# Splitting x's first columns into four parts, casting positions on GpSimd, and taking the cosine's quarter turn as the sine's bias

## The chip, the cores and the metric

One Trainium2 chip, all 8 cores. The time is device microseconds of the slowest core, the median of repeated runs. The cores work apart from each other: each makes 128 of the 1024 output tokens and recomputes from x what it needs of earlier tokens. A core has TensorE (PE) for matmuls, VectorE (DVE), ScalarE (ACT) and GpSimd (POOL) for elementwise work, and SyncE (SP), whose queue issues nearly all DMAs. The engines run their own instruction lists in order and meet only at semaphores.

## The reference

```python
h = rms_norm(x, g_pre_mix)
z = h @ w_in                       # q_r, k_r, v_r, gate, c_q, c_kv, k_pe
inv_freq = ROPE_BASE ** (-arange(0, d, 2) / d)
ang = pos[..., None] * inv_freq
cos, sin = jnp.cos(ang), jnp.sin(ang)
k_r = [k1 * cos - k2 * sin, k2 * cos + k1 * sin]       # the same for q_r, k_pe and part of q_m
... retention, attention, w_o, feed-forward, per-layer embedding
```

The block is a hybrid decoder layer of width 1024 over 1024 tokens, float32. What this case touches is its first stage: `x @ w_in` for the key, value and latent columns of all tokens, and the tables of sines and cosines for the rotation of the keys. Positions are int32 and reach 5119, so the angles need a careful reduction to the range of the sine.

## The kernel before, in words

**First stage.** The 1184 columns (keys 512, values 512, latents 160) are computed for eight tiles of 128 tokens. To keep float32 accuracy each operand is split into a high part (rounded to the fast format) and a low part (the rest), and three products are summed: high with high, x low with w high, x high with w low (`PASSES`). The weight comes in eight slices `k` of 128 features (`raw(k)`, 596 KB each). Of each slice ACT makes the high part (`split_w` of ACT, line 771), then DVE the low part in two halves (`split_w` of DVE, line 1082). Tiles 0 and 1 run together, slice by slice as the weight arrives (`first_tiles`, 144 matmuls of line 1526). Their x comes in parts by features, `FIRST_PARTS`: slices 0 and 1, slices 2 and 3, slices 4 to 7, each part for both tiles (`first_slots`). ACT makes the high part (line 777), GpSimd the low part (line 717). Tiles 2 to 7 then run one at a time, 72 matmuls each (`slots` of the tensor program).

**What tile 2 waits for.** Its x must be split by DVE (`split_x`, line 1087), and tile 0's results must have left PSUM: by DVE's rotation products (`key_products`, line 1141) and by ACT's copies of latents and values (`latents`, lines 802 to 808, the last being `v_rows`). `key_products(0)` and ACT's queue both stand behind the sine table: ACT runs, in this order, `square_x(0)`, `square_x(1)` (line 789, they need x in rows), `split_x(2)` (line 784), `sines(0)` (lines 823 and 824), a copy of the identity (line 848) and `latents(0)`.

**The angles.** DVE computes them in `ANGLE_STEPS` = 18 dependent steps (`angle_step`): two casts of the positions, a product with the frequencies, then two rounds of taking whole turns off, a clamp, an absolute value, and a subtraction of a quarter turn, since cos a = sin(pi/2 - |a|). The steps are written between DVE's low parts of the weight: `FIRST_ANGLES = KD - ANGLE_STEPS // 3`, so the three steps of each slice begin at slice 2 and end at slice 7. A second set of 18 steps, for the core's own columns, follows in tiles 0 and 1.

**SP's queue.** DMAs are issued in written order. `slots(t)` brings x of tile t into `x_raw`, which holds tile 0's first columns until then; so `slots(2)` waits for GpSimd's last low part of the first columns: `sp.wait_ge(s.x_first_lo, 2 * len(FIRST_PARTS))`. Behind it in the queue stand `rows(1)` (x of tile 1 in rows, which ACT squares), the core's own x, the gains, the tables and `rows(2)`. Two transfers into one `x_row` slot are ordered by ACT's squares.

## Time and profile before

| | us |
|---|---|
| median of 3 runs | 353.61 (353.03 to 353.74) |
| the profiled execution | 352.93 |
| its span on the slowest core (core 3) | 351.4 |
| spans of the eight cores | 348.9 to 351.4 |
| PE busy on core 3 | 339.4 (97%) |
| DVE, ACT, POOL busy | 216.0, 157.3, 68.2 |

The span is from the first to the last instruction of the slowest core; the time adds 1.5 us to it. PE is busy nearly all the time, so what counts is where it stands still, and whether it is delayed as a whole. The page's chain of work that ended last gives PE 83%, and in the first 5% of the span also the weight's transfers and DVE's angle steps.

### The profile page before, as it was taken

The page shows a single profiled execution, that of the slowest core. Times are in us where ns is not written, and L with a number is a line of the kernel's source. Part 1 is how long each engine was busy: PE and PEld are TensorE (multiplying, and loading weights), DVE is VectorE, ACT ScalarE, POOL GpSimd, SP SyncE. Part 2 cuts the span into 40 slices and gives each one's busy share as a digit, 9 for nine tenths or more (in the row PEclk, how much of TensorE's full clock was granted, in tenths as well). Part 3 has the DMA queues.
Part 4 walks back from the last instruction along what each step waited for, and adds up shares of the span by engine and source line. Part 5 has one row for each costly group of instructions (what it writes and reads, how often), then busy time and mean ns, then how long its engine had stood idle before and what let it go on. Part 6 is the DMA issues. An engine that isn't in the chain of part 4 may idle for free.

```text
span 351.4 us, 7410 instructions; the slowest of 8 cores (348.9 to 351.4 us)
## 1 busy us (share of the span) xinstructions
PE 339.4 (97%) x2414; PEld 309.7 (88%) x2414; DVE 216.0 (61%) x474; ACT 157.3 (45%) x328; POOL 68.2 (19%) x105
## 2 busy tenths in 40 slices
PE   6999999999999999999999999999999999999892
PEld 6899889899899999978879997999999999999692
DVE  0699894447313245875658035488876766786864
ACT  3565822423402233853565115455544434464653
POOL 2232675516324170022212000000000000000003
PEclk9899999999999999999999999999999999999898
DMA  6998699332000099980000069999999999995001
GB/s 160 298 336 300 182 323 337 120 119 99 25 0 0 9 292 332 335 309 2 0 4 2 0 214 291 354 278 315 320 330 315 328 313 314 315 323 188 2 1 60
DMA packets 20057, 68.92 MB, mean 196 GB/s; under 512 B 2226, under 2 KB 3634, under 8 KB 20020
## 3 DMA queue, kind: packets, MB, share of 16 engines
q1 hardware_dynamic: 19444, 67.58, 59.7%
q10 hardware_dynamic: 576, 0.87, 0.9%
q8 instruction: 20, 0.33, 0.4%
q14 instruction: 17, 0.14, 0.2%
HBM read 67.92 MB, written 0.52 MB: 195 GB/s over the span
## 4 chain that ended last, share of the span: by engine, by line
PE 83%; issue 5%; DVE 5%; DMA 3%; ACT 2%; SPq 1%; DVEq 0%; POOLq 0%; POOL 0%; ACTq 0%
PE banks L1609 27%; PE banks L1526 22%; PE banks L1905 9%; PE banks L1812 4%; PE banks L1794 3%; PE banks L1938 3%; DMA w_raw<-in_w_kvl 3%; PE banks L1767 3%; PE banks L1779 2%; PE banks L1583 1%; PE banks L1761 1%; PE banks L1883 1%; PE banks L1687 1%; PE banks L1667 1%; DVE rope_cos L1119 1%
## 5 line engine op out<-in xcount | busy, mean ns | idle before, releaser
L1609 PEld LDWEIGHTS banks<-h_own,unit_slot 128*128 128x128 f32 x864 | 100.8, 190 | 2.2 <-issue 0.5
L1609 PE MATMUL banks<-h_own,unit_slot 128*128 128x130 f32 x864 | 101.9, 275 | 0.2
L1526 PE MATMUL banks<-w_kvl,x_part 128*128 128x336 f32 (+1 forms) x504 | 94.1, 346 | 1.6 <-ACT w_kvl L771 1.5
L1526 PEld LDWEIGHTS banks<-w_kvl,x_part 128*128 128x128 f32 x504 | 84.1, 190 | 10.3 <-issue 2.5
L1023 ACT ACTIVATE conv_acc<-up_normed,gains 128x128 f32<-128x128 f32 x44 | 19.3, 487 | 27.3 <-DVE up_normed L1411 27.2
L1905 PE MATMUL banks<-part,ffn_inner 128*128 128x512 f32 x88 | 27.8, 405 | 0.0
L1424 DVE SCALAR_TENSOR_TENSOR conv_acc<-up_normed,gains,conv_acc 128x128 f32<-128x128 f32 x88 | 25.1, 346 | 1.4 <-ACT conv_acc L1023 1.4
L1141 DVE SCALAR_TENSOR_TENSOR rope_products<-banks,rstd_x,rope_cos 128x512 f32<-128x512 f32 x8 | 6.0, 750 | 31.8 <-PE banks L1526 31.4
L802 ACT ACTIVATE lat_raw<-banks,rstd_x 128x160 f32<-128x160 f32 x8 | 3.1, 393 | 48.3 <-PE banks L1526 48.3
L753 POOL TENSOR_TENSOR rstd_row<-total_row,neghalf 128x1 f32<-128x1 f32 x2 | 1.1, 552 | 113.1 <-DVE total_row L1458 113.1
L1082 DVE SCALAR_TENSOR_TENSOR w_kvl<-w_raw,w_kvl 128x592 fp32r<-128x592 f32 x16 | 14.6, 926 | 11.8 <-ACT w_kvl L771 11.8
L744 POOL TENSOR_SCALAR probs<-probs,inverse 128x1024 f32<-128x1024 f32 (+1 forms) x9 | 10.0, 1117 | 52.8 <-DVE inverse L1334 52.8
L1014 ACT ACTIVATE part<-unit_slot 128x1024 fp32r<-128x1024 f32 x18 | 18.6, 1043 | 0.0
L1905 PEld LDWEIGHTS banks<-part,ffn_inner 128*128 128x128 f32 x88 | 15.9, 188 | 2.7
L1030 ACT ACTIVATE gelu<-conv_acc 128x128 f32<-128x128 f32 x22 | 6.8, 310 | 22.5 <-DVE conv_acc L1424 22.5
L1905 PE MATMUL banks<-part_rows,ffn_inner 128*128 128x512 f32 x44 | 16.1, 407 | 0.0
L1415 DVE TENSOR_TENSOR part<-unit_slot,part 128x1024 fp32r<-128x1024 f32 x13 | 15.8, 1217 | 0.0
L1340 DVE TENSOR_TENSOR probs_T<-banks,probs_T 128x512 fp32r<-128x512 f32 x16 | 10.3, 684 | 9.0 <-ACT probs_T L948 9.0
L1411 DVE TENSOR_TENSOR up_normed<-banks,norm_own 128x260 f32<-128x260 f32 x22 | 9.4, 426 | 10.4 <-PE banks L1609 10.2
L1812 PE MATMUL banks<-mix,unit_slot 128*128 128x130 f32 x128 | 15.3, 276 | 0.0
L1812 PEld LDWEIGHTS banks<-mix,unit_slot 128*128 128x128 f32 x128 | 14.7, 190 | 0.2 <-issue 0.2
L1415 DVE TENSOR_TENSOR part<-unit_slot,part_rows 128x1024 fp32r<-128x1024 f32 x12 | 14.5, 1216 | 0.1
(235 smaller groups left out, 554.0 us busy)
## 6 DMA issues: line engine op xcount, KB each, us to landing
unit_slot<-in_units SPq DMA_DIRECT2D x98, 512.0 KB, 7.1
w_raw<-in_w_kvl SPq DMA_DIRECT2D x7, 596.0 KB, 12.4
x_row<-in_x_rows SPq DMA_DIRECT2D x8, 512.0 KB, 7.5
x_raw<-in_x_turned SPq DMA_DIRECT2D x6, 512.0 KB, 6.2
row_gains<-in_row_gains SPq DMA_DIRECT2D x2, 512.0 KB
mask_raw<-in_masks SPq DMA_DIRECT2D x1, 640.0 KB, 6.9
consts<-in_consts SPq DMA_DIRECT2D x1, 582.0 KB, 10.1
x_own<-in_x_own SPq DMA_DIRECT2D x1, 520.0 KB, 9.9
```

The costliest lines, as they stand in the source:

```text
L1014: act.activation(m.parts[0][i % PARTS], m.slots[u % RING], ACT.Copy).then_inc(s.part_hi, 1)
L1023: act.activation(m.acc[:, j % 2, i, :], m.up[:, j % 2, i, HALO:OWN], ACT.Identity, scale=m.gains[:, C_TAP2 + c:C_TAP2 + c + 1], bias=m.gai ...
L1082: dve.scalar_tensor_tensor(m.w[1][:, k, cols], m.w_raw[:, k, cols], m.w_in[:, k, 0:1], m.w[0][:, k, cols].bitcast(F32), ALU.mult, ALU.subt ...
L1415: dve.tensor_tensor(m.parts[1][i % PARTS], m.slots[MOVING[i] % RING], m.parts[0][i % PARTS].bitcast(F32), ALU.subtract).then_inc(s.part_lo, 1)
L1424: return dve.scalar_tensor_tensor(acc, z[:, i, HALO - back:OWN - back], m.gains[:, tap + c:tap + c + 1], acc, ALU.mult, ALU.add)
L1526: last = pe.matmul(out, m.x[xi][t][:, k, :], m.w[wi][:, k, a:b], start=(k == 0 and xi + wi == 0), stop=(k == KD - 1 and (xi, wi) == end))
L1609: last = pe.matmul(out, w[:, k, :], acts[:, k, :], start=(k == 0), stop=(k == KD - 1))
L1767: last = pe.matmul(out, lat[a], m.lat_T[b][:, cols], start=False, stop=(a == 1))
L1794: last = pe.matmul(ps[:, 6, 0:2 * P], m.lat_parts[a][:, t, :], m.prob_T[b][:, t, :, :], start=(t == 0 and a + b == 0), stop=(t == TILES - ...
L1812: return pe.matmul(ps[:, MIX_BANKS[b // 2], (b % 2) * OWN:(b % 2 + 1) * OWN], w[:, k * P:(k + 1) * P], m.mix[:, k, :], start=(k == 0 and b ...
L1905: last = pe.matmul(ps[:, 4 + c, :], m.f[a][:, j % F_SLOTS, :], column_half(m.parts[b][j % PARTS], c), start=(j == 0 and a + b == 0), stop= ...
L1938: return pe.matmul(gate_bank(ps, q), m.x2_T[a][:, k, :], column_block(m.parts[b][(FF_TILES + k) % PARTS], q), start=False, stop=(k == KD - ...
```

## The change

Four things are changed.

1. `FIRST_PARTS` has four parts: the last, slices 4 to 7, becomes (4, 6) and (6, 8). SP issues (4, 6) where the old part stood, and (6, 8) behind `raw(5)`. ACT and GpSimd split four parts per tile instead of three, in pieces of 256 columns where the last was 512.
2. The two casts of the positions run on GpSimd, behind its second part. The first real angle step on DVE waits for them.
3. The quarter turn is no longer subtracted by DVE: ACT's sine takes it as a bias, a column of constants that GpSimd fills at the start, and ACT waits for one fill more. The table has 15 steps on DVE and the own columns 16 (a product that was done twice is dropped as well).
4. `FIRST_ANGLES` becomes 8 - 15 // 3 = 3: the steps begin one slice later and still end at slice 7.

Two semaphores are dropped: the variance matmuls count on the one of the means, and the halves of the first score's maximum on DVE's own. Neither moves an instruction.

```diff
-FIRST_PARTS = ((0, 2), (2, 4), (4, KD))
+FIRST_PARTS = ((0, 2), (2, 4), (4, 6), (6, KD))
...
-ANGLE_STEPS = 18
-FIRST_ANGLES = KD - ANGLE_STEPS // 3
+POSITIONS = 2
+TABLE_STEPS = 15
+OWN_STEPS = 17
+FIRST_ANGLES = KD - TABLE_STEPS // 3
...
-    for k in range(4, KD):
-        raw(k)
+    raw(4)
+    raw(5)
+    first_slots(3)
+    raw(6)
+    raw(7)
     rows(0)
...
+    pool.memset(m.quarter_turn, float(np.pi / 2)).then_inc(s.filled, 1)
...
+        if part == 1:
+
+            pool.wait_ge(s.consts_in, 16)
+            pool.tensor_copy(m.pos_rows_f, m.pos_rows).then_inc(s.angle_step, 1)
+            pool.wait_ge(s.angle_step, 1)
+            pool.tensor_copy(m.pos_own_f, m.pos_own).then_inc(s.angle_step, 1)
...
-        act.wait_ge(s.angle_step, (1 + own_columns) * ANGLE_STEPS)
+        act.wait_ge(s.angle_step, POSITIONS + TABLE_STEPS + own_columns * (OWN_STEPS - 1))
...
-        act.activation(m.cos[:, cols], m.cos[:, cols], ACT.Sin, scale=-1.0).then_inc(s.trig, 1)
+        act.activation(m.cos[:, cols], m.cos[:, cols], ACT.Sin, scale=-1.0, bias=m.quarter_turn[:, 0:1]).then_inc(s.trig, 1)
...
-    act.wait_ge(s.filled, 2)
+    act.wait_ge(s.filled, 3)
...
-        if k in (1, 3):
+        if k in (1, 3, 5):
             split_first((k + 1) // 2)
...
-            ins = dve.tensor_scalar(a[:, cols], a[:, cols], -float(np.pi / 2), None, ALU.add)
```

DVE's list in the first stage, from slice 2 on. `w_kvl_49` is the weight's low part, `rope_cos` and `rope_sin` hold the angles while they are computed. Before:

```order
L1104 CAST pos_rows_f<-consts 128x8
L1082 SCALAR_TENSOR_TENSOR w_kvl_49<-w_raw,w_kvl_48 128x592
L1106 CAST pos_own_f<-consts 128x130
L1108 TENSOR_TENSOR rope_cos<-pos_rows_f,consts 128x384
L1082 SCALAR_TENSOR_TENSOR w_kvl_49<-w_raw,w_kvl_48 128x592
L1115 TENSOR_SCALAR rope_sin<-rope_cos 128x384
L1082 SCALAR_TENSOR_TENSOR w_kvl_49<-w_raw,w_kvl_48 128x592
L1117 TENSOR_SCALAR rope_sin<-rope_sin 128x384
```

And now, from slice 2's low parts (the last two of the x7) to the end of slice 3:

```order
L1092 SCALAR_TENSOR_TENSOR w_kvl_49<-w_raw,w_kvl_48 128x592 x7
L1113 TENSOR_TENSOR rope_cos<-pos_rows_f,consts 128x384
L1092 SCALAR_TENSOR_TENSOR w_kvl_49<-w_raw,w_kvl_48 128x592
L1120 TENSOR_SCALAR rope_sin<-rope_cos 128x384
L1122 TENSOR_SCALAR rope_sin<-rope_sin 128x384
```

The casts are gone, and the product with the frequencies has moved from slice 2 to slice 3.

The end of that list before, from slice 7's first low part to the split of tile 2's x:

```order
L1082 SCALAR_TENSOR_TENSOR w_kvl_49<-w_raw,w_kvl_48 128x592
L1121 TENSOR_SCALAR rope_sin<-rope_cos 128x384
L1082 SCALAR_TENSOR_TENSOR w_kvl_49<-w_raw,w_kvl_48 128x592
L1123 SCALAR_TENSOR_TENSOR rope_cos<-rope_sin 128x384
L1125 TENSOR_SCALAR rope_cos<-rope_cos 128x384
L1087 TENSOR_TENSOR x_third_54<-x_raw,x_third_53 128x1024
```

And now:

```order
L1092 SCALAR_TENSOR_TENSOR w_kvl_49<-w_raw,w_kvl_48 128x592
L1124 SCALAR_TENSOR_TENSOR rope_cos<-rope_sin,rope_cos 128x384
L1092 SCALAR_TENSOR_TENSOR w_kvl_49<-w_raw,w_kvl_48 128x592
L1126 TENSOR_SCALAR rope_sin<-rope_cos 128x384
L1128 SCALAR_TENSOR_TENSOR rope_cos<-rope_sin 128x384
L1097 TENSOR_TENSOR x_third_54<-x_raw,x_third_53 128x1024
```

From slice 3 to here DVE has ten low parts and fifteen steps in both kernels.

SP's queue from the weight's third slice on, before and then now:

```order
L609 DMA w_raw<-in_w_kvl 128x1192
L615 DMA x_raw<-in_x_turned 128x512
L615 DMA x_second<-in_x_turned 128x512
L609 DMA w_raw<-in_w_kvl 128x1192 x4
L627 DMA x_row<-in_x_rows 128x1024
L622 DMA x_raw<-in_x_turned 128x1024
L627 DMA x_row<-in_x_rows 128x1024
```

```order
L609 DMA w_raw<-in_w_kvl 128x1192
L615 DMA x_raw<-in_x_turned 128x256
L615 DMA x_second<-in_x_turned 128x256
L609 DMA w_raw<-in_w_kvl 128x1192 x2
L615 DMA x_raw<-in_x_turned 128x256
L615 DMA x_second<-in_x_turned 128x256
L609 DMA w_raw<-in_w_kvl 128x1192 x2
L627 DMA x_row<-in_x_rows 128x1024
L622 DMA x_raw<-in_x_turned 128x1024
L627 DMA x_row<-in_x_rows 128x1024
```

Half of the old part (256 KB) stands behind slices 4 and 5 of the weight.

## Rows read from the trace of the kernel before

**Rows 1.** All cores: span, and mean granted TensorE clock.

```profile
core 1: 351.2 us, clock 0.985
core 3: 351.4 us, clock 0.986
core 6: 351.2 us, clock 0.985
```

**Rows 2.** PE's timeline, cores 3, 1, 6: start, us, engine, line, operation, [idle before].

```profile
8.36 28.25 PE L1526 MATMUL banks<-w_kvl,x_part 128*128 128x512 f32 x144 [1.49 <-ACT w_kvl L771]
37.26 2.93 PE L1526 MATMUL banks<-w_kvl,x_third 128*128 128x512 f32 x15 [0.65 <-ACT v_rows L808]
...
9.48 27.77 PE L1526 MATMUL banks<-w_kvl,x_part 128*128 128x512 f32 x144 [2.83 <-ACT w_kvl L771]
37.25 2.93 PE L1526 MATMUL banks<-w_kvl,x_third 128*128 128x512 f32 x15
...
37.33 2.93 PE L1526 MATMUL banks<-w_kvl,x_third 128*128 128x512 f32 x15 [0.41 <-ACT v_rows L808]
```

**Rows 3.** Stretches of core 3, busy by engine, granted clock, DMA share, GB/s.

```profile
10.00:15.00 5.00, 5.00 (x21) 4.51 (x20) 2.89 (x4) 3.25 (x4) 2.28 (x2) 0.66 0.96 304
240.00:280.00 40.00, 40.00 (x308) 37.91 (x307) 30.62 (x82) 19.53 (x38) 0.00 (x0) 1.00 1.00 321
```

**Rows 4.** DVE's timeline on core 3.

```profile
17.07 0.56 DVE L1108 TENSOR_TENSOR rope_cos<-pos_rows_f,consts 128x384 f32<-128x384 f32 x1
17.93 0.83 DVE L1082 SCALAR_TENSOR_TENSOR w_kvl<-w_raw,w_kvl 128x592 fp32r<-128x592 f32 x1 [0.30 <-ACT w_kvl L771]
18.68 1.46 DVE L1115 TENSOR_SCALAR rope_sin<-rope_cos 128x384 f32<-128x384 f32 x1
20.06 1.87 DVE L1082 SCALAR_TENSOR_TENSOR w_kvl<-w_raw,w_kvl 128x592 fp32r<-128x592 f32 x1
26.63 0.35 DVE L1115 TENSOR_SCALAR rope_sin<-rope_cos 128x384 f32<-128x384 f32 x1
34.11 0.36 DVE L1125 TENSOR_SCALAR rope_cos<-rope_cos 128x384 f32<-128x384 f32 x1
```

**Rows 5.** ACT's timeline on core 3.

```profile
22.04 1.29 ACT L771 ACTIVATE w_kvl<-w_raw 128x1184 fp32r<-128x1184 f32 x1 [0.71 <-DMA w_raw<-in_w_kvl]
30.27 1.06 ACT L789 ACTIVATE x_row<-x_row 128x1024 f32<-128x1024 f32 x1 [1.50 <-DMA x_row<-in_x_rows]
31.33 1.04 ACT L784 ACTIVATE x_third<-x_raw 128x1024 fp32r<-128x1024 f32 x1
34.56 0.52 ACT L823 ACTIVATE rope_sin<-rope_sin 128x384 f32<-128x384 f32 x1 [2.19 <-DVE rope_cos L1125]
34.99 0.51 ACT L824 ACTIVATE rope_cos<-rope_cos 128x384 f32<-128x384 f32 x1
36.65 0.41 ACT L808 ACTIVATE v_rows<-banks,rstd_x 128x176 f32<-128x176 f32 x1
```

**Rows 6.** POOL's timeline on core 3.

```profile
6.79 0.72 POOL L717 TENSOR_TENSOR x_part<-x_raw,x_part 128x256 fp32r<-128x256 f32 x1 [5.27 <-ACT x_part L777]
13.49 1.27 POOL L717 TENSOR_TENSOR x_part<-x_second,x_part 128x256 fp32r<-128x256 f32 x1
18.49 1.43 POOL L717 TENSOR_TENSOR x_part<-x_raw,x_part 128x512 fp32r<-128x512 f32 x1 [3.73 <-ACT x_part L777]
19.88 1.42 POOL L717 TENSOR_TENSOR x_part<-x_second,x_part 128x512 fp32r<-128x512 f32 x1
127.46 1.25 POOL L736 CAST masks<-mask_raw 128x1280 fp32r<-128x1280 f32 x1
```

**Rows 7.** SP's queue on core 3.

```profile
21.38 0.33 SPq L622 DMA_DIRECT2D x_raw<-in_x_turned  x1
21.75 0.68 SPq L627 DMA_DIRECT2D x_row<-in_x_rows  x1
36.10 0.38 SPq L627 DMA_DIRECT2D x_row<-in_x_rows  x1
```

**Rows 8.** ACT on core 3: the square of tile 3's row.

```profile
42.70 1.06 ACT L789 ACTIVATE x_row<-x_row 128x1024 f32<-128x1024 f32 x1 [0.71 <-DMA x_row<-in_x_rows]
```

**Rows 9.** ACT on core 4: its square of tile 1's row.

```profile
31.92 1.06 ACT L789 ACTIVATE x_row<-x_row 128x1024 f32<-128x1024 f32 x1 [2.18 <-DMA x_row<-in_x_rows]
```

More of the change, by code:

```diff
@@ L258, in place @@
     m.ones = sb("ones", P)
-    m.neghalf, m.eps = sb("neghalf", 1), sb("eps", 1)
+    m.neghalf, m.eps, m.quarter_turn = sb("neghalf", 1), sb("eps", 1), sb("quarter_turn", 1)
     m.pos_rows = m.consts[:, K_POS_ROWS:K_POS_ROWS + TILES].bitcast(I32)
@@ L469, in place @@
     s.o_sq = sem("o_sq")
-    s.var_done = sem("var_done")
     s.var_read = sem("var_read")
@@ L477, in place @@
     s.score_half = sem("score_half")
-    s.top_half = sem("top_half")
     s.exp_half = sem("exp_half")
@@ L1092, in angle_step @@
     def angle_step(n):
-        nth, n = n, n % ANGLE_STEPS
-        cols = slice(0, ANG_ROWS) if nth < ANGLE_STEPS else slice(ANG_ROWS, ANGLES)
-        if nth == 0:
+        nth = n + POSITIONS
+        n, cols = (n + 2, slice(0, ANG_ROWS)) if n < TABLE_STEPS else (n - TABLE_STEPS + 1, slice(ANG_ROWS, ANGLES))
+        dve.wait_ge(s.angle_step, nth)
+        if nth == POSITIONS:
             dve.wait_ge(s.consts_in, 16)
-        else:
-            dve.wait_ge(s.angle_step, nth)
         step, unit = (n - 3) % 6, (4096.0, 1.0)[(n - 3) // 6] if 3 <= n < 15 else None
         magic, pi_below = 1.5 * 2.0 ** 23, 3.1415925
-        if nth == 0:
-            ins = dve.tensor_copy(m.pos_rows_f, m.pos_rows)
-        elif nth == 1:
-            ins = dve.tensor_copy(m.pos_own_f, m.pos_own)
-        elif nth == 2:
+        if nth == POSITIONS:
             ins = dve.tensor_tensor(a[:, cols].rearrange("p (t f) -> p t f", t=TILES), m.pos_rows_f.unsqueeze(2).broadcast_to([P, TILES, NFREQ]),
@@ L1121, in angle_step @@
             ins = dve.tensor_scalar(whole[:, cols], a[:, cols], pi_below, -pi_below, ALU.min, ALU.max)
-        elif n == 16:
+        else:
             ins = dve.scalar_tensor_tensor(a[:, cols], whole[:, cols], -1.0, whole[:, cols], ALU.mult, ALU.max)
-        else:
-            ins = dve.tensor_scalar(a[:, cols], a[:, cols], -float(np.pi / 2), None, ALU.add)
         ins.then_inc(s.angle_step, 1)
@@ L1210, in vector_program @@
         if t in (0, 1):
-            for n in range(ANGLE_STEPS + t * ANGLE_STEPS // 2, ANGLE_STEPS + (t + 1) * ANGLE_STEPS // 2):
+            for n in range(TABLE_STEPS + 8 * t, TABLE_STEPS + 8 * (t + 1)):
                 angle_step(n)
@@ L1284, in variance @@
         pairs = slice(2 * half, 2 * half + 2)
-        dve.wait_ge(s.var_done, half + 1)
+        dve.wait_ge(s.mean_done, 2 + half + 1)
         dve.tensor_scalar(m.o_sq[:, pairs, :], halves(ps[:, 7, :]), 1.0, EPS, ALU.mult, ALU.add).then_inc(s.var_read, 1)
@@ L1318, in top @@
             dve.wait_ge(s.score_half, 1)
-            dve.tensor_reduce(m.half_top[:, 0:1], ps[:, 0, :], AX, ALU.max, negate=True).then_inc(s.top_half, 1)
+            own(dve.tensor_reduce(m.half_top[:, 0:1], ps[:, 0, :], AX, ALU.max, negate=True))
             dve.wait_ge(s.score_done, 1)
-            dve.tensor_reduce(m.half_top[:, 1:2], ps[:, 1, :], AX, ALU.max, negate=True).then_inc(s.top_half, 1)
-            dve.wait_ge(s.top_half, 2)
+            own(dve.tensor_reduce(m.half_top[:, 1:2], ps[:, 1, :], AX, ALU.max, negate=True))
             dve.tensor_tensor(m.neg_top[:, 0:1], m.half_top[:, 0:1], m.half_top[:, 1:2], ALU.min).then_inc(s.top_ready, 1)
@@ L1721, in variance_o @@
             pe.wait_ge(s.var_read, 1)
-        head_mean(half, m.o_sq, s.var_done)
+        head_mean(half, m.o_sq, s.mean_done)
     uk = take(U_UK)
```

## The prediction

> **What bounds the kernel now.** I read the cores first, then PE's timeline in the first 40 us on several cores, then the lists of DVE, ACT, POOL and SP in the same stretch, and last the stretches behind it. The reader is to see three things.
>
> First, the slowest cores are three that lie close together, 1, 3 and 6, at 351.2 to 351.4 us [rows 1]. A gain has to reach all of them.
>
> Second, from tile 2 on PE is full: between 240 and 280 us it is busy 40.00 of 40.00 at full clock [rows 3]. On core 3 tile 2 starts at 37.26 and the span ends at 351.4, 314.1 later; on core 1 it is 37.25 and 351.2, 313.95 later [rows 1, 2]. So what the change does to the time is what it does to the start of tile 2, passed on one to one, and nothing later in the program is moved by it.
>
> Third, what sets that start. On core 3 the 144 matmuls of tiles 0 and 1 run from 8.36 to 36.61, and PE then stands still for 0.65 us, until ACT's `v_rows` is out at 36.65 + 0.41 = 37.06 [rows 2, 5]. ACT is there so late because its sine waited 2.19 us for DVE's last angle step, which ends at 34.11 + 0.36 = 34.47 [rows 4, 5]. From 34.47 to 37.26 it is 2.79 us of fixed work. Before that end DVE has no idle time back to slice 3's first low part at 17.93, whose input comes from ACT and a weight transfer. The bound is thus a chain on DVE, 16.54 us long, from w high of slice 3 to the last step. But PE itself is close behind: the gap is 0.65 us on core 3, 0.41 on core 6, and on core 1 there is none, its matmuls run into tile 2 without a break [rows 2]. These cores have lost time earlier, at half clock: the granted clock is 0.66 over 10 to 15 us on core 3, a mixture of 2.4 and 1.2 GHz, behind a wait of 1.49 us for the first weight [rows 2, 3]. Nothing that the change moves lies before that wait except one small fill, so I leave it as it is.
>
> **The change part by part.**
>
> *Three steps fewer on DVE.* Two casts and the quarter turn leave DVE's list. This looks like a shorter chain and is not. The casts and the product with the frequencies ran in slice 2, where DVE then waited 0.30 us for slice 3 anyway [rows 4]. Now the steps begin at slice 3. From 17.93 on there are ten low parts and fifteen steps, as before; the only difference is that the product (0.56) is inside the stretch and the quarter turn (0.36) is not [rows 4]. That is 0.56 - 0.36 = +0.20, less what overlaps at the ends: I take +0.17. The freed time in slice 2 becomes waiting. It would be a gain only if slice 3's weight came earlier, and no transfer ahead of it is changed.
>
> *The casts on GpSimd.* They run behind the part that ends at 13.49 + 1.27 = 14.76, and GpSimd's next work came 3.73 us later, at 18.49 [rows 6]. The trace has no cast of this size there. From below a cast costs nothing visible, from above the cast of 128x1280 at 1.25 us [rows 6] twice, 2.5 us, for 8 and 130 columns; even that ends at 17.3, before slice 3's first step on DVE. I take 0. Were the cover gone, DVE's first step would wait by the excess.
>
> *Four parts instead of three.* Bytes are the same, and half of the old part moves behind slices 4 and 5 of the weight. 256 KB at some 320 GB/s [rows 3] is 0.8 us: these two slices land 0.8 us earlier, the later ones when they did. DVE never waited for them (its stretch has no idle), so the gain there is 0. ACT has four short copies for two longer ones, in time in which it waits for DMA (0.71 before slice 5 [rows 5]): 0.
>
> *GpSimd against DVE.* In the stretch that bounds, GpSimd's two low parts of 1.43 and 1.42 us met two DVE instructions. One step took 1.46 where the same form takes 0.35 alone, and a low part took 1.87 instead of 0.83 [rows 4, 6]: DVE lost 1.11 + 1.04 = 2.15 us to them. It also goes the other way, 1.27 for a GpSimd piece that takes 0.72 alone [rows 6]. Now there are four pieces of 0.72, two near 18.3 and two near 23, all beside a busy DVE. Before, each piece cost DVE its length less about 0.35; by that four cost 4 x 0.37 = 1.5. If each costs its full length it is 2.9. The floor is 0. I take the middle of the two near ones, 2.2, which is +0.05 against 2.15. Ends for the range: -2.15 (capped by PE, below) and +0.75.
>
> The Trainium skill, page "SBUF — State Buffer", section "Who interferes with whom", says that DVE with two SBUF inputs or in a two-port mode and GpSimd share one port pair, held for a whole instruction, while the other fully blocks. By that rule four shorter locks cost in sum what two long ones do, up to 2.9 if each meets a fresh DVE instruction; the trace agrees with blocking, 1.46 against 0.35.
>
> *The bias.* The cosine's activation stands on the chain (34.99 and then the copies up to 37.06) [rows 5]. Its price with a column as bias is not in the trace. The nearest rows: 1184 wide with a column as scale takes 1.29, 1024 wide without one 1.04; at 1.04/1024 per column the difference explains 0.16 of 0.25, so the operand costs about 0.1 [rows 5]. Below, it is 0. I take +0.1.
> The page "ScalarE: Activation LUTs" of the Trainium skill, section "What ACT_TABLE_LOAD costs", gives about 93 ns for each such pointer operand, a rule that speaks against this edit; by it the sum below would be the same.
>
> *A later transfer.* `slots(2)` waits for GpSimd's last piece of the first columns, and now this is the part that comes behind slice 5. Slice 5's high part started at 22.04; 0.8 earlier and 1.29 long it ends at 22.5 [rows 5]; two copies of x end at 22.9 and 23.3, and GpSimd's two pieces, each 0.72 to 1.27, end near 25.2 [rows 6]. The issue moves from 21.38 to about 25.3 [rows 7]. Behind it wait `rows(1)`, the own x, the gains, the tables and `rows(2)`. `rows(1)` is what counts: it was issued at 21.75 and landed at 30.27, behind a full queue [rows 5, 7]. Issued at 25.7 it may still land near 30.3 to 31, as slices 6, 7 and `rows(0)` stand ahead of it. ACT needs 31.33 - 30.27 + 1.04 = 2.10 us from landing to its sine, which starts at 34.56 [rows 5], so landing may slip to 32.4. I take 0.
>
> *The dropped semaphores, the own columns' steps, the fill.* The steps lie beside tiles 2 and 3, where PE is full; the fill is 0.1 us ahead of an ACT that idles. 0.
>
> **Sum.** +0.17 + 0.05 + 0.1 = +0.3 us at the start of tile 2, on core 3 from 37.26 to about 37.6. Against the profiled execution's own 352.93 that is 353.2; this execution was 0.68 below the median of 353.61, so I forecast the median at 353.9. Smaller than about 0.7 us (0.2%) is what a measurement of this kernel can't tell from no change.
>
> **Rivals.**
>
> *A. The DVE chain does get shorter, by less locking or an earlier start.* For it: 2.15 us of locking are in the chain, and it is not sure that short pieces block as long ones do. Against it as a gain: PE is right behind. Core 3 can win 0.65, core 6 0.41, core 1 nothing [rows 2]; the slowest core would be core 1 at 351.2, so 0.2 us: 353.4. For more than 0.7 us tiles 0 and 1 would also have to run without their half clock on all cores, which took about (1 - 0.66) x 5 = 1.7 us on core 3 [rows 3]. Both together give up to 353.6 - 1.5 = 352.1.
>
> *B. `rows(1)` comes late (slower).* Place: ACT's second square before the sine. `rows(3)`, issued with a nearly empty queue, took 36.10 to 42.70, 6.6 us; `rows(1)` before took 8.5 us [rows 5, 7, 8]. From 25.7 these land at 32.3 and 34.2. The point from which it decides is 32.4. With 6.6 us nothing is lost, with 8.5 us ACT's sine starts at 36.3 instead of 34.56, +1.75 us; the middle is +0.8. Core 4 shows this path at work already: its row landed at 31.92 [rows 9], so by the same 2.10 its sine could not start before 34.02. Time: 354.4 to 355.4. Against it: the 8.5 us were waiting behind bytes that are fewer now.
>
> *C. The lock costs its full length (slower).* Four pieces each meet a fresh DVE instruction: +0.75 + 0.17 + 0.1 = +1.0, 354.6. It also delays the last low parts of the weight, which PE's last matmuls of tiles 0 and 1 read; DVE's list puts the final one about 1 us before the last step (0.35 + 0.56 and the hand-over), so PE would be held by no more than that.
>
> **How the numbers follow.** Forecast, start of tile 2 within -0.2 to +0.7 us: 0.64. A with both conditions, beyond -0.7: 0.13. B and C beyond +0.7: 0.23. The forecast's own range is 353.4 to 354.3. The 8 in 10 range leaves out half of A's far end and the upper half of B: 352.8 to 354.8. Faster by over 0.2% 0.13, within 0.2% 0.64, slower 0.23.
>
> **What would show it.** On core 3 DVE's first low part of slice 3 should still start near 17.9 and its last angle step end between 34.0 and 35.2, with four stretched instructions near 18 to 20 and 23 to 25 instead of two. DVE should show idle time of about 1 us before slice 3. `slots(2)` should be issued near 25, and ACT's second square start before 32.4. ACT's cosine should take 0.6. If PE's gap before tile 2 is gone on all cores and the time is down by 0.7 us or more, the step that fails is that nothing before the first weight is moved, or that PE stands close behind. If ACT's sine starts right behind its `split_x(2)`, it was B.

## The result, and the profile after

The changed kernel takes 354.05 us (median; 353.02 to 355.87, 22 runs) beside 353.28 for the kernel before (352.48 to 354.19, 22 runs). The ratio is 1.0022, 95% interval 1.0013 to 1.0032: slower by about 0.8 us, where +0.3 was forecast. The profiled execution took 353.64.

All eight cores of the changed kernel, from the view of the cores (span, mean granted clock), to set beside [rows 1]:

```profile
core 0: 350.4 us, clock 0.985
core 1: 352.1 us, clock 0.981
core 2: 351.7 us, clock 0.988
core 3: 351.1 us, clock 0.985
core 4: 349.8 us, clock 0.990
core 5: 350.1 us, clock 0.991
core 6: 350.6 us, clock 0.983
core 7: 351.5 us, clock 0.990
```

One execution moves by a microsecond from core to core. So two steadier numbers are used below. One is the mean span over all cores and all undisturbed executions: 350.93 for the changed kernel (standard error 0.06), 350.51, 350.38 and 350.41 for the kernel before in three sets of runs, so +0.5. The other is read from the profiled run of each kernel: how long after DVE's first low part of slice 3 tile 2 starts on PE. In the kernel before that is 19.31 to 19.33 on seven cores and 19.51 on core 4, mean 19.34. In the changed kernel it is 19.79 to 20.50, mean 20.01.

DVE's timeline on core 1, the slowest of the changed kernel (start, us, engine, line, operation, idle before and who ended it), to set beside [rows 4]; L1092 is the low part of the weight, L1113 the product with the frequencies, the other lines are angle steps:

```profile
18.06 0.83 DVE L1092 SCALAR_TENSOR_TENSOR w_kvl<-w_raw,w_kvl 128x592 fp32r<-128x592 f32 x1 [0.94 <-ACT w_kvl L781]
18.81 1.10 DVE L1113 TENSOR_TENSOR rope_cos<-pos_rows_f,consts 128x384 f32<-128x384 f32 x1
19.83 1.32 DVE L1092 SCALAR_TENSOR_TENSOR w_kvl<-w_raw,w_kvl 128x592 fp32r<-128x592 f32 x1
...
23.76 2.12 DVE L1124 SCALAR_TENSOR_TENSOR rope_cos<-rope_sin,rope_cos 128x384 f32<-128x384 f32 x2
...
30.45 0.55 DVE L1124 SCALAR_TENSOR_TENSOR rope_cos<-rope_sin,rope_cos 128x384 f32<-128x384 f32 x1
31.50 0.56 DVE L1124 SCALAR_TENSOR_TENSOR rope_cos<-rope_sin,rope_cos 128x384 f32<-128x384 f32 x1 [0.51 <-DVE rope_cos L1124]
31.98 0.83 DVE L1092 SCALAR_TENSOR_TENSOR w_kvl<-w_raw,w_kvl 128x592 fp32r<-128x592 f32 x1
...
34.41 0.56 DVE L1128 SCALAR_TENSOR_TENSOR rope_cos<-rope_sin 128x384 f32<-128x384 f32 x1
```

Four things are to be seen. Slice 3 starts where it did on this core (18.06, 17.92 before), behind 0.94 us of idle time. The chain to the last step's end is 34.97 - 18.06 = 16.91, 0.38 more than the 16.53 of this core before. The stretched instructions are four: 1.10, 1.32 and a pair of steps of 2.12 that takes 1.22 alone, in all (1.10 - 0.56) + (1.32 - 0.83) + (2.12 - 1.22) = 1.93 us, less than the 2.15 before. And there is a gap that the kernel before does not have: 0.51 us idle between two steps that follow each other in slice 6. It stands at that instruction on all eight cores, always 0.51, though core 2 reaches it at 32.42 and core 0 at 29.81. On cores 3 and 4 the chain is longer still, 17.28 and 17.61: there DVE also waited 0.28 and 0.61 us for the high part of slice 4, since ACT had waited 2.19 and 2.48 us for its transfer. In the profiled runs below such a wait stands in kernels with four parts only, on 5 of 64 cores, and on none of 48 with three.

ACT and SP on the same core, to set beside [rows 5, 7]:

```profile
32.71 1.07 ACT L799 ACTIVATE x_row<-x_row 128x1024 f32<-128x1024 f32 x1 [4.25 <-DMA x_row<-in_x_rows]
33.76 1.05 ACT L794 ACTIVATE x_third<-x_raw 128x1024 fp32r<-128x1024 f32 x1
35.06 0.53 ACT L833 ACTIVATE rope_sin<-rope_sin 128x384 f32<-128x384 f32 x1 [0.25 <-DVE rope_cos L1128]
35.49 0.60 ACT L834 ACTIVATE rope_cos<-rope_cos,quarter_turn 128x384 f32<-128x384 f32 x1
...
25.54 0.33 SPq L622 DMA_DIRECT2D x_raw<-in_x_turned  x1
25.91 0.43 SPq L627 DMA_DIRECT2D x_row<-in_x_rows  x1
```

The cosine takes 0.60 (0.51 before). Row 1 of x, issued at 25.91, is there at 32.71, 6.8 us later, and the sine waited only 0.25 us for DVE: the row is nearly the later of the two. By core its square starts between 29.39 and 32.71. On core 5 (32.38) the row binds, and not by the sine: ACT's split of tile 2's x stands behind the square, DVE's split waits 0.30 us for it, and PE then waits for DVE's rotation products.

### The profile page after: what moved, and what is told of

It reads as the page before. It is cut to its first block, busy times and chain, and to the rows that moved or that the text cites. A ratio compares the mean times of both kernels' runs of the same rounds, so it can differ in the third digit from the quotient of the medians.

```text
span 352.1 us, 7421 instructions; the slowest of 8 cores (349.8 to 352.1 us)
## 1 busy us (share of the span) xinstructions
PE 338.9 (96%) x2414; PEld 309.5 (88%) x2414; DVE 213.5 (61%) x469; ACT 157.4 (45%) x330; POOL 70.3 (20%) x110
## 4 chain that ended last, share of the span: by engine, by line
PE 85%; issue 4%; DVE 3%; DMA 3%; ACT 2%; SPq 1%; DVEq 0%; POOLq 0%; POOL 0%; ACTq 0%
PE banks L1611 28%; PE banks L1528 22%; PE banks L1907 8%; PE banks L1814 4%; PE banks L1769 4%; PE banks L1796 3%; DMA w_raw<-in_w_kvl 3%; PE banks L1940 3%; PE banks L1781 2%; PE banks L1763 1%; DVE rope_cos L1124 1%; PE banks L1585 1%; PE banks L1885 1%; PE banks L1689 1%; PE banks L1669 1%
## 5 line engine op out<-in xcount | busy, mean ns | idle before, releaser
L1528 PEld LDWEIGHTS banks<-w_kvl,x_part 128*128 128x128 f32 x504 | 85.0, 192 | 11.4 <-issue 3.6
L1092 DVE SCALAR_TENSOR_TENSOR w_kvl<-w_raw,w_kvl 128x592 fp32r<-128x592 f32 x16 | 14.0, 889 | 12.8 <-ACT w_kvl L781 12.8
```

The source lines that it names most:

```text
L1092: dve.scalar_tensor_tensor(m.w[1][:, k, cols], m.w_raw[:, k, cols], m.w_in[:, k, 0:1], m.w[0][:, k, cols].bitcast(F32), ALU.mult, ALU.subt ...
L1528: last = pe.matmul(out, m.x[xi][t][:, k, :], m.w[wi][:, k, a:b], start=(k == 0 and xi + wi == 0), stop=(k == KD - 1 and (xi, wi) == end))
```

## The experiments

Each was run beside the kernel before on the same chip. The table has, for each, the ratio; the mean core span less that of the kernel before in the same job; the chain (first low part of slice 3 to the last angle step, as most cores have it); the start of tile 2 behind that low part, mean of eight cores, less 19.34; and a number at the scores, near 147 us, which is explained below. The last three are from one profiled run each, and on a core where PE was late by itself tile 2 starts late whatever the chain: core 2 of the parts alone (21.21) and one core each of e3, e6, e8 and e12 (20.4 to 20.8) put 0.1 to 0.25 us into that column. The differences of mean spans have a standard error of 0.09 to 0.14 us.

| kernel | ratio (95%) | span | chain | tile 2 | scores |
|---|---|---|---|---|---|
| before | 1 | 0 | 16.52 | 0 | 0 |
| changed | 1.0022 (1.0013 to 1.0032) | +0.5 | 16.90 to 17.61 | +0.66 | -0.10 |
| parts alone | 1.0024 (1.0009 to 1.0039) | +0.46 | 16.44 | +0.44 | +0.26 |
| angles alone | 1.0018 (1.0005 to 1.0030) | +0.55 | 17.14 | +0.80 | -0.10 |
| changed, row first | 1.0011 (1.0002 to 1.0021) | +0.49 | 16.9 | +0.50 | -0.10 |
| before, row first | 1.0007 (0.9994 to 1.0019) | +0.12 | 16.52 | -0.03 | -0.01 |
| changed, row first, 1 more on DVE | 1.0009 (0.9999 to 1.0019) | +0.13 | 16.50 | +0.29 | -0.10 |
| changed, row first, 10 more | 1.0018 (1.0007 to 1.0028) | +0.78 | 16.91 | +0.61 | +0.25 |
| changed, 1 more | 1.0020 (1.0005 to 1.0034) | +0.35 | 16.50 | +0.35 | -0.10 |
| before, 15 more | 1.0010 (0.9998 to 1.0022) | +0.05 | 16.92 | +0.38 | -0.26 |
| bias alone | 1.0009 (0.9994 to 1.0024) | +0.04 | 16.05 | -0.17 | +0.13 |
| parts, row first | 1.0020 (1.0005 to 1.0035) | +0.22 | 16.24 to 16.45 | -0.02 | +0.27 |
| parts, row first, bias | 1.0010 (0.9994 to 1.0026) | +0.09 | 15.84 | -0.26 | +0.26 |
| steps from slice 2 | 1.0002 (0.9987 to 1.0017) | -0.06 | 14.03 | -0.26 | -0.10 |

### The two halves of the change

**e2_parts_only**: the kernel before with the four parts and the merged semaphores.

```diff
-FIRST_PARTS = ((0, 2), (2, 4), (4, KD))
+FIRST_PARTS = ((0, 2), (2, 4), (4, 6), (6, KD))
```

> The kernel before with only the four parts (their transfers, copies and GpSimd pieces) and the two semaphores merged; the 18 angle steps are those of before. Late-row theory: slower than before by most of the 0.77 us, some 0.4 to 0.7 us, with rows(1) landing up to 32.7 us. Chain theory: within 0.1 us of before, as no step is moved; GpSimd's four short pieces cost DVE 1.5 to 2.9 us where two long ones cost 2.15.

It is slower by 0.24%. The chain is 0.08 shorter (16.44), so the four short locks do not hurt. But on cores 1, 3 and 6 tile 2 starts 0.7 to 1.0 us later than where the chain puts it. ACT and DVE on core 6:

```profile
31.55 1.06 ACT L790 ACTIVATE x_row<-x_row 128x1024 f32<-128x1024 f32 x1 [2.71 <-DMA x_row<-in_x_rows]
32.60 1.05 ACT L785 ACTIVATE x_third<-x_raw 128x1024 fp32r<-128x1024 f32 x1
33.55 0.51 ACT L824 ACTIVATE rope_sin<-rope_sin 128x384 f32<-128x384 f32 x1
...
32.66 0.36 DVE L1126 TENSOR_SCALAR rope_cos<-rope_cos 128x384 f32<-128x384 f32 x1
33.75 1.23 DVE L1088 TENSOR_TENSOR x_third<-x_raw,x_third 128x1024 fp32r<-128x1024 f32 x1 [0.73 <-ACT x_third L785]
```

DVE's last step ends at 33.02 and the sine could start at 33.11; it starts at 33.55, right behind the split, without a wait. That is rival B's signature. DVE's split waits 0.73 us for ACT as well, a second way from the late row to PE. Core 2 is another matter: PE runs into tile 2 without a break there, and its 21.21 makes over half of the +0.44.

**e3_angles_only**: the changed kernel with three parts.

> The changed kernel with three parts again: casts on GpSimd, quarter turn as bias, steps from slice 3. Chain theory: +0.3 us against before (353.6), and on each core tile 2 starts 0.3 us later counted from DVE's first low part of slice 3. Late-row theory: no change against before, since slots(2) is issued at 21.4 us again; from the chain it takes at most the 0.3.

Slower by 0.18% with the row in time on every core: by the mean span the angles alone cost as much as the whole, which is more than the +0.3 us of either expectation. The two long locks are there as before (1.65 and 1.85 against 0.56 and 0.83: 2.11 us), and the chain is 17.14. Of these +0.62, 0.41 is the gap of 0.52 us, which stands on all eight cores here too (two steps in a row normally have 0.10 between them). The rest, +0.21, is the product in the stretch and the quarter turn out of it.

**e7_bias_only**: the kernel before, with the quarter turn as the bias and nothing else.

```diff
-ANGLE_STEPS = 18
+ANGLE_STEPS = 17
...
-        act.activation(m.cos[:, cols], m.cos[:, cols], ACT.Sin, scale=-1.0).then_inc(s.trig, 1)
+        act.activation(m.cos[:, cols], m.cos[:, cols], ACT.Sin, scale=-1.0, bias=m.quarter_turn[:, 0:1]).then_inc(s.trig, 1)
```

> The kernel before with the bias alone: the quarter turn's step on DVE is gone (0.36 us and 0.11 before it), the cosine takes a bias column; casts stay on DVE, three column parts, old order of the transfers. Step theory: the chain from slice 3 to the last angle step is 16.05 (16.52 before), the tail 2.89 (2.80), so DVE's side allows tile 2 0.38 us sooner, where PE lets it: 18.9 to 19.3 behind slice 3 by core; the time is 352.9 to 353.3. Rival (a bubble as in the changed kernel appears here too, since the program is changed): chain 16.4 to 16.5, time 353.3 to 353.6.

The chain (16.05) and the tail (2.89) are as expected to the hundredth. Tile 2 gains only 0.17 in the mean, since PE is now the bound on four cores. The median, 353.63, lies above the expected range and cannot be told from the kernel before.

### The order of the transfers

**e1_rows_first_on_after** and **e4_rows_first_on_before**: one line moved in SP's queue.

```diff
     rows(0)
-    slots(2)
     rows(1)
+    slots(2)
```

> The changed kernel with one edit: SP issues rows(1) ahead of slots(2), so the second square's row no longer waits behind the transfer that needs GpSimd's last piece. Late-row theory (the change costs time because rows(1) is issued near 25 us instead of 21.7 and lands at 30 to 32.7 us, on the worst cores too late for the sine): the rare long executions (up to 355.9) go, rows(1) lands before 30 us on every core, and the time falls by 0.3 to 0.8 us against the changed kernel, to 353.3 to 353.7. Chain theory (only the +0.2 us of the step exchange and the +0.1 us of the bias column): nothing moves, 354.0, ratio to before 1.001 to 1.003.

> The kernel before with rows(1) ahead of slots(2). Late-row theory: before has slack of 0.7 to 2.2 us on most cores and none on one in eight, so a gain of 0 to 0.2 us, which is within noise. Chain theory: 0. If it gains more than 0.4 us, the row was binding more often than the one profile showed.

With the row first, its square starts between 28.38 and 29.89 on all cores of the changed kernel (29.39 to 32.71 without), and the sine waits for nothing but DVE. Tile 2 wins 0.16 us in the mean, core 5's own wait is gone, and the mean span does not move (+0.49 against +0.5). The ratio fell from 1.0022 to 1.0011, with intervals that touch. On the kernel before it changes nothing. So the late row takes at most a small part here: it hides behind the longer chain.

### The gap between two steps

What is it? It stands at the same instruction on all cores, not at the same moment. Two rivals: it belongs to those two dependent steps, or to their place in DVE's instruction list. In the compiled program each wait is an instruction of its own. Counted from the list's start (five register moves, two barrier instructions and a branch come first), slots 57 to 60 hold, by kernel:

```
                          57           58           59           60
changed, angles alone     wait         first step   wait         second step of the pair
changed + 1               low part     wait         first step   wait
changed + 10              wait         L1121        wait         L1123
before                    low part     wait         step         wait
before + 15               wait         first step   wait         second step of the pair
steps from slice 2        wait         low part     wait         step
```

So adding small instructions at the start, where DVE is idle, moves other work onto slot 59 and changes nothing else.

```diff
+    dve.memset(m.spare, 0.0)
     for k in range(KD):
         for half in range(2):
             split_w(k, half)
```

**e6_one_more_on_dve** (with the row first):

> The changed kernel with row 1 of x ahead of the last weight slots (its run gave 353.86, and DVE idle of 0.52 us between two consecutive steps of slice 6 on all eight cores), and one tiny VectorE memset ahead of the first low part, which finds DVE idle. Place theory: the 0.52 us hangs on how many instructions DVE has behind it; one more moves it to the step before, which stands behind a low part: the idle time of 0.52 is gone from where it was, and is then shorter or elsewhere; tile 2 starts up to 0.4 us sooner behind slice 3 (19.4 to 19.8 in place of 19.8), the time 353.5 to 353.9. Dependency theory: the 0.52 us belongs to these two steps and stays: 19.8 and 353.9.

The gap is gone on all eight cores, the chain falls from 16.9 to 16.50, the mean span from +0.49 to +0.13 (0.36, standard error 0.16). The ratios, 1.0011 and 1.0009, do not tell the two apart.

**e9_ten_more_on_dve**:

> The changed kernel with row 1 of x ahead of the last weight slots, and ten tiny VectorE memsets ahead of the first low part (one such memset took the 0.52 us of idle time between the two steps of slice 6 away). Place theory: the idle time belongs to one slot of DVE's instruction stream, waits counted as instructions of their own (slot 59 of the stream as it is listed, the wait of that second step). Ten more instructions put the wait of the step L1123 of slice 5, which follows L1121 directly, on that slot: the 0.4 to 0.5 us now stands ahead of that step, at about 27.5, and none between the two steps of slice 6; the chain from slice 3 to the last angle step is 16.9 again (16.50 with one memset). Rival (any added instruction takes the idle time away, or it goes with the two steps of slice 6): chain 16.5, or the idle time back where it was.

DVE on core 1, slices 5 and 6:

```profile
27.58 0.35 DVE L1121 TENSOR_SCALAR rope_sin<-rope_cos 128x384 f32<-128x384 f32 x1
28.44 0.36 DVE L1123 TENSOR_SCALAR rope_sin<-rope_sin 128x384 f32<-128x384 f32 x1 [0.51 <-DVE rope_sin L1121]
...
30.68 1.22 DVE L1125 SCALAR_TENSOR_TENSOR rope_cos<-rope_sin,rope_cos 128x384 f32<-128x384 f32 x2
```

The gap stands ahead of L1123 and the pair of slice 6 is whole again (1.22 for both), on all cores. Nine more instructions that do nothing take the mean span from +0.13 to +0.78 (0.65, standard error 0.19). Both rivals, that the gap belongs to the two steps of slice 6 and that any added instruction removes it, fall.

**e11_before_plus_fifteen**: the kernel before, with nothing changed but the place.

> The kernel before with fifteen tiny VectorE memsets ahead of the first low part and nothing else. Place theory: they put the wait of the second of the two consecutive steps of slice 4 on slot 59 of DVE's stream, so the kernel before gets the idle time that it never had: 0.5 us between these two steps at about 25.5 on all cores, chain 16.93 in place of 16.52, tile 2 0.4 us later where PE does not set it, time 353.5 to 353.8. The same memsets move another such place 256 slots on, where the kernel before has 0.55 us of DVE idle ahead of the first q_pad product at 147 (0.17 in the changed kernel): that becomes 0.17, and gives 0.38 back if that product is on the path. Rival (the idle time is no matter of the place): chain 16.52, time 353.2.

```profile
24.77 0.55 DVE L1120 SCALAR_TENSOR_TENSOR rope_cos<-rope_sin,rope_cos 128x384 f32<-128x384 f32 x1
25.82 0.56 DVE L1120 SCALAR_TENSOR_TENSOR rope_cos<-rope_sin,rope_cos 128x384 f32<-128x384 f32 x1 [0.50 <-DVE rope_cos L1120]
```

On all eight cores, chain 16.90 to 16.95. The kernel before has the gap when it is moved there. Its mean span does not grow, which a second such place, at the scores, can account for.

**How often the place recurs.** When every DVE instruction is set beside the same one in the other kernels, extra idle time of 0.34 to 0.41 us on all eight cores stands only where the compiled list has a wait on slot 59, 187, 315, 443, 571, 699 or 955, so every 128 slots. Slot 187 has it in e7 and e12, 443 in e2, e6, e8 and e10, 571 in the changed kernel, e1, e3, e5, e6 and e10, 699 in e2, e8, e9, e11 and e12, 955 in the changed kernel, e1, e3 and e5. A wait on slot 827 shows up to 0.28, and several other waits on these slots show a part of it or nothing, behind a long instruction or a longer wait. So each added instruction moves all these places at once, and a difference in time between two kernels of the table is not the gap in the chain alone.

**The attention scores.** DVE near 147 us on core 3: the last product ahead of the scores (`q_pad`) and the two reductions that the first exponential waits for. Before:

```profile
147.23 0.69 DVE L1270 TENSOR_TENSOR q_pad<-q_cos,consts 64x520 f32<-64x520 f32 x1 [0.55 <-DVE q_cos L1264]
147.85 0.68 DVE L1319 TENSOR_REDUCE half_top<-banks 128x1 f32<-128x512 f32 x1
148.45 0.67 DVE L1321 TENSOR_REDUCE half_top<-banks 128x1 f32<-128x512 f32 x1
```

Changed:

```profile
146.66 0.69 DVE L1273 TENSOR_TENSOR q_pad<-q_cos,consts 64x520 f32<-64x520 f32 x1 [0.17 <-DVE q_cos L1267]
147.28 0.67 DVE L1322 TENSOR_REDUCE half_top<-banks 128x1 f32<-128x512 f32 x1
148.13 0.69 DVE L1324 TENSOR_REDUCE half_top<-banks 128x1 f32<-128x512 f32 x1 [0.18 <-DVE half_top L1322]
```

Two things differ. The idle time ahead of `q_pad` is 0.55 before and 0.17 in the changed kernel; before, the wait ahead of it is slot 315 of the list, 256 slots behind slot 59. And the reductions are 0.60 apart before and 0.85 in the changed kernel: the merged semaphore makes the second wait for the first. From the first `q_lat` product to the first exponential it is 6.21 before, and the table's last column is what each kernel adds to that: the merged semaphore alone +0.26 (parts alone; parts, row first), the stalled slot moved away alone -0.26 (before, 15 more; it now stands among the four `q_lat` products, which take 1.75 in place of 1.68), both -0.10 (changed). With the bias alone slot 315 is the wait between the reductions; they are 1.08 apart and `q_pad` has 0.17. PE stands behind this: its first product with `q_pad`, on core 3 before, with the parts alone, and changed:

```profile
150.27 0.72 PE L1687 MATMUL banks<-q_pad,k_T 64*128 64x130 f32 x8 [0.23 <-DVE q_pad L1270]
...
150.28 0.72 PE L1687 MATMUL banks<-q_pad,k_T 64*128 64x130 f32 x8 [0.48 <-DVE q_pad L1271]
...
149.96 0.72 PE L1689 MATMUL banks<-q_pad,k_T 64*128 64x130 f32 x8
```

Within one execution, the time from the start of tile 2 to the first exponential differs from that of the kernel before by the table's last column, to 0.02 us in all thirteen kernels (mean of eight cores). So this much is passed on at least to there. The column misses what comes behind it: with one memset (e6, e10) PE waits 0.1 us more in all for `q_pad` than before, though the column says -0.10.

**The end of the program.** One more place lies on the last stretch. DVE's first product of the last stage, on core 3 before and changed, where the wait ahead of it is slot 955:

```profile
343.08 0.42 DVE L1493 TENSOR_TENSOR ple_e<-banks,ple_sigmoid 128x256 f32<-128x256 f32 x1 [1.32 <-ACT ple_sigmoid L1059]
...
342.88 0.77 DVE L1495 TENSOR_TENSOR ple_e<-banks,ple_sigmoid 128x256 f32<-128x256 f32 x2 [1.71 <-ACT ple_sigmoid L1069]
```

From PE's last matmul to the end of the span it is 7.00 us before and 7.17 in the changed kernel (means of eight cores); it is 7.17 and 7.18 in e3 and e1 and 7.09 in e5, which have the same wait on slot 955, and 6.95 to 7.04 in the other nine.

**e10_after_plus_one**: the changed kernel as it is, with one instruction more.

> The changed kernel as it is, old order of row 1 and the last slots, with one tiny VectorE memset ahead of the first low part. If the idle 0.4 us in the angle steps is what the forecast left out: chain from slice 3 to the last step 16.5 to 16.7 in place of 16.9 to 17.1, which leaves the late row less cover, so that one to three cores have a sine that waits for the second square; mean core span 350.6 to 350.8 (350.93 without the memset, 350.4 to 350.5 before), time 353.4 to 353.8. Rival (the late row takes back all that the chain gives): 353.9 to 354.1.

The chain is 16.50 again, and the late row shows what it would have cost: on cores 3, 4 and 6 the sine now starts 0.5 to 0.8 us behind the last step, held by the row. On core 6 (ACT, DVE, PE):

```profile
32.77 1.06 ACT L800 ACTIVATE x_row<-x_row 128x1024 f32<-128x1024 f32 x1 [3.50 <-DMA x_row<-in_x_rows]
33.83 1.04 ACT L795 ACTIVATE x_third<-x_raw 128x1024 fp32r<-128x1024 f32 x1
34.78 0.51 ACT L834 ACTIVATE rope_sin<-rope_sin 128x384 f32<-128x384 f32 x1
...
34.98 1.23 DVE L1098 TENSOR_TENSOR x_third<-x_raw,x_third 128x1024 fp32r<-128x1024 f32 x1 [1.02 <-ACT x_third L795]
...
37.77 1.54 PE L1530 MATMUL banks<-w_kvl,x_third 128*128 128x512 f32 x7 [1.68 <-DVE rope_products L1145]
```

PE stands still for 1.68 us there. What it waits for last is DVE's rotation products, which stand behind DVE's split of tile 2's x, and that split waited 1.02 us for ACT's. The mean span is +0.35, where the changed kernel has +0.5 and the row in time would have given +0.13 (e6). By these means the late row takes about half back of the 0.4 us that the chain gives, but each difference has an error of 0.1 us or more. The time, 353.78, lies just inside the first expectation (353.4 to 353.8), and so does the mean span.

### Other versions

**e8_parts_rows_first** and **e12_parts_rows_bias**: four parts with the row in time, the second with the bias and the casts left on DVE.

> The kernel before with four column parts alone (its run with the old order of transfers gave 354.07, with row 1 late on four of eight cores) and row 1 of x issued ahead of the last weight slots. Late-row theory: the row lands in time on all cores, no core's sine waits for ScalarE's second square, tile 2 starts 19.24 us behind slice 3 everywhere, and the time is 353.1 to 353.5. Rival (the four parts cost something by themselves, in the first tiles' order on PE or in the lock): 353.9 to 354.1 though the row is in time.

> A version of its own: the four column parts and the cosine's bias of the changed kernel, but the position casts stay on DVE where they were, and row 1 of x goes ahead of the last weight slots. Chain theory: four parts with the row in time gave a chain of 16.24 to 16.45, the bias alone took 0.47 from it and gave 0.09 back behind it, so the chain is 15.8 to 16.0 and DVE's side allows tile 2 18.7 to 18.9 behind slice 3, where PE lets it; PE is then the bound on most cores. Time 352.9 to 353.3, at best 0.1 per cent under the kernel before. Rival (PE or the opening transfers set the start of tile 2 in all such versions): 353.2 to 353.6.

**e5_steps_from_slice_2**: three parts, row first, and the steps one slice earlier.

```diff
-FIRST_ANGLES = KD - TABLE_STEPS // 3
+FIRST_ANGLES = KD - 1 - TABLE_STEPS // 3
```

> Three column parts as before, row 1 of x issued ahead of the last weight slots, casts on GpSimd and the bias as in the changed kernel, but the fifteen table steps start one weight slice earlier, in slice 2. Chain theory (the DVE chain ahead of tile 2 sets the start of tile 2): the steps' part in front of slice 3 falls into DVE's idle time of 0.9 to 1.8 us before that slice, so tile 2 starts when PE is through, 19.2 to 19.4 us after DVE's slice 3 or earlier (20.0 in the changed kernel), and the time is 353.0 to 353.5, that of the kernel before. If the 0.51 us of DVE idle between the two consecutive steps of slice 6 is tied to those two steps, it stays between the steps that follow each other there; if it is tied to a place in DVE's instruction stream, it is now in front of another instruction, as the steps stand two low parts earlier. Rival (the time does not hang on tile 2's start): 353.9 as in the changed kernel.

In e8 the chain and the row are as the theory says on six cores, and yet its 353.80 lies above the expected range and it is slower by 0.2% (+0.22 in the mean). The first reading, that tile 2 is all that counts, misses here; the scores' +0.27 fits it. e12 has the shortest chain in which DVE still matters, 15.84, gains 0.26 at tile 2 and loses 0.26 at the scores: no change, as its rival said. e5 takes DVE out of it altogether (the last step ends 4.75 us and more ahead of tile 2, and PE runs into tile 2 without a break on all cores):

```profile
35.80 1.53 PE L1525 MATMUL banks<-w_kvl,x_part 128*128 128x336 f32 x8
37.27 2.08 PE L1525 MATMUL banks<-w_kvl,x_third 128*128 128x512 f32 x10
```

It gets back what the change lost and nothing beyond: 353.38 beside 353.17. No version here beats the kernel before by more than can be measured.

## Why the prediction was right, and where it was not

The median lies inside the range (352.8 to 354.8) and 0.15 us from the forecast of 353.9. That is partly luck with the level: the forecast started from 353.61, the median of three runs of the kernel before, and 22 runs gave 353.28. In the difference the forecast said +0.3 and "within 0.2%", and +0.8 (0.5 to 1.1) came, just over that bound.

- **What bounds.** Right: the start of tile 2. Over the kernels of the table the mean span follows the sum of the two columns on the right, mostly within 0.15 us and always within 0.3. The start of tile 2 alone follows it less well (0.20 us off in the root mean square, 0.14 with the scores). "Nothing later in the program is moved by it" was wrong: two places at the scores are moved, by +0.26 and -0.37, and the stretch behind the last matmul by +0.17.
- **Three steps fewer: +0.17.** Measured +0.21 (angles alone, less the gap). Right.
- **The casts on GpSimd, 0.** Right. They are no part of the chain on any core: they end 1.5 to 3.4 us ahead of DVE's product with the frequencies, also on core 2, where they waited 1.5 us for the constants' transfer.
- **Four parts, 0.** The part's own term held on six cores. On cores 3 and 4 "DVE never waited for them" did not: it waited 0.28 and 0.61 us for slice 4. Why its transfer was late there is open.
- **GpSimd against DVE: +0.05, too high by 0.3.** The four short locks cost 1.93 us on core 1 (1.84 to 2.04 by core) against 2.15. With the gap out of the way the chain is 16.50 (e6), which is 16.52 + 0.21 - 0.23: the locks gave back 0.2. Rival C (full length, +0.75) is refuted. Each of the four pieces still met and stretched a DVE instruction, by 0.45 to 0.54 us where the piece takes 0.72 alone. The Trainium skill, page "SBUF — State Buffer", section "Who interferes with whom", has the two engines hold a shared port pair in turn, and the trace agrees with it in kind.
- **The bias: +0.1.** Measured 0.60 against 0.51, tail 2.89 against 2.80, in every kernel that has it. Right.
- **What no step had: the gap.** The sum of the terms assumed that fifteen steps and ten low parts in another order take the same time. The order put a wait between two dependent steps on slot 59, and that cost +0.41 on all cores. It is the size of half of the measured difference, and on core 1 the whole of the miss in the chain: 16.52 + 0.21 - 0.23 + 0.41 = 16.91.
- **`rows(1)` later, taken as 0.** The issue moved to 24.6 to 25.9 by core, where 25.7 was computed. The square started 4.6 to 7.2 us later, 6.8 to 7.2 on the three cores where it was last, nearer the lower of the two prices (6.6 and 8.5). The limit of 32.4 us for core 3 was right in kind, but it counted the way by the sine only; the way by DVE's split of tile 2's x binds 0.2 us earlier (core 5: row at 32.38, PE at 37.38). In the changed kernel one core is held by the row, because the longer chain has pushed the limit out on the others; with the gap removed (e10) or without the angle change (e2) three to four cores are, and pay up to 1 us.
- **The dropped semaphores, 0.** Wrong: the second reduction now waits 0.18 us for the first, 0.25 us in all, on the path. That the stalled slot left the same place (`q_pad` 3.96 us behind the first `q_lat` product before, 3.59 now) hid this.

Of the signs that it named for core 3 all but one came: the end of the chain (34.18), four stretched instructions, 0.95 us idle, issue at 24.74, the square at 30.36, the cosine at 0.60. Slice 3, though, started at 16.90 and not near 17.9, so the end of the chain lay in its range with a chain 0.74 us longer. Looking at that end alone would not have shown the miss. The line that showed the miss is the idle time between two instructions of the same engine.

What remains open: what happens in slot 59. The runs show the place and the price, 0.41 us there and 0.38 at slot 315, and that such places are 128 slots apart. The Trainium skill, page "Runtime: NRT & Kernel Launch", section "Instruction fetch mechanics", says that an engine's instructions are refilled in blocks of 256 and that crossing a block boundary is mostly hidden. The trace agrees with neither as it stands: the spacing is half of that, counted in the compiled list, and at most of these places 0.34 to 0.41 us is seen. That the stall is an instruction refill is a guess, not shown. Also open is how much of the slowest core's +0.8 over the mean core's +0.5 comes from the late row. And a kernel that has the bias and all such slots in harmless places was not run; the table's sum for it would be about 0.4 us less than before (-0.17 and -0.26), but the same sum said -0.36 for e5, where -0.06 was measured.

## What to carry to other kernels

When a chain of dependent steps on one engine is reordered, compare the start-to-start times of neighbours in both traces and look for idle time whose releaser is the same engine; if it sits at the same instruction on all cores, add one cheap instruction in front and see whether it moves. A sum of instruction times does not contain it: here an added instruction that does nothing shortened the chain by 0.40 us, nearly as much as the removed quarter turn did (0.47). It moves every such place at once, so look at the whole list afterwards. And a merged semaphore is a new wait: look at the two instructions that now share it.

## What the runs showed of the hardware that was not expected

- A wait on certain slots of DVE's compiled list is followed by 0.34 to 0.41 us of extra idle time: slot 59 in the changed kernel, e1, e3, e9 and e11; slot 315 in the kernel before, e2, e4, e8, e9 and e12 (0.35 to 0.38) and in e7, where it puts two reductions 0.48 us farther apart; and other slots at steps of 128. In e5 a wait stands on slot 59 behind a low part of 0.83 us, and nothing of it is seen. Where an instruction and not a wait stands on slot 59 (kernel before, e2, e4, e6, e7, e8, e10, e12) there is none either.
- Two dependent steps in a row have 0.10 us between them; a dependent product with a wait on its own engine's semaphore has 0.17.
- Halving GpSimd's pieces from 512 to 256 columns (four in place of two) made DVE lose less, not more: 1.93 us (core 1) against 2.15 (core 3 before).
- An activation with a column as bias took 0.60 where the same one without took 0.51 (128x384).
